# Gather from the unscaled sum with norm-scaled picks, and a separate total buffer

### Which function is being tuned?

```python
x = x + token_mixers(h, ...)             # the "sum" that the kernel keeps in x_sb
h = rms_norm(x, g_ffn)                   # x * rsqrt(mean(x*x) + EPS) * g_ffn
x = x + hier_moe(h, ...)
return rms_norm(x, g_final)

# hier_moe: top group of 4, then top 2 of its 8 experts; combine holds their weights
hid = silu(einsum("td,edf->tef", h, w_gate)) * einsum("td,edf->tef", h, w_up)
y = einsum("tef,efd->td", hid * combine[..., None], w_down)
# T = 256 tokens, d = 2048, 32 experts, f = 512
```

### What does the change do?

Four things change together. The pass of ScalarE that made `h2` is gone. VectorE makes for each pair of experts four small matrices `scaled_pick`, which hold the token's norm factor where `pick` holds 1; the gathers multiply the sum itself (`x_sb`) by them, and read every eighth word of it, where `h2` was contiguous in channels. The expert outputs are added into `total`, which lies where `h2` lay; expert 0 reads `x_sb` and writes `total`. Those words are free until then, and so three pieces of expert 0 (down 0 and 1 there, down 2 in words that the rows of the outputs use later) are loaded once, outside the ring; the ring keeps its 19 slots for the other 381 pieces. Last, the second gate-and-up step of expert 0 moves ahead of the second half of the first gather.

```diff
+HELD_ONCE = {("down", 0, 0): H2, ("down", 0, 1): H2 + 2048, ("down", 0, 2): LATE_ROUNDED + L_HIGH}
...
+RING_PIECES = [p for p in PIECES if p not in HELD_ONCE]
...
 def slot_of(kind, X, q):
-    return PIECES.index((kind, X, q)) % NSLOT
+    if (kind, X, q) in HELD_ONCE:
+        return NSLOT + list(HELD_ONCE).index((kind, X, q))
+    return RING_PIECES.index((kind, X, q)) % NSLOT
...
-        h2 = at(H2, TT, KC, P)
+        total = at(H2, TT, D)
+        scaled_pick = at(LATE + 512, TT, 2, SLOTS)
...
-        g_last = at(SLOT_AT[len(PIECES) % NSLOT], D)
+        g_last = at(EXTRA, D)
...
             sp.wait_ge(chunk_used, CHUNKS)
+            for p in HELD_ONCE:
+                load(p)
             for k in range(2):
                 load_piece(i + k)
             i += 2
             sp.wait_ge(route_pe, 8)
             load_piece(i)
             assert i + 1 == NSLOT
-            for i in range(NSLOT, len(PIECES)):
-                sp.wait_ge(weights_used, used_by(*PIECES[i - NSLOT]))
+            for i in range(NSLOT, len(RING_PIECES)):
+                sp.wait_ge(weights_used, used_by(*RING_PIECES[i - NSLOT]))
                 load_piece(i)
...
+            def tokens(t, c):
+                return x_sb[:, t, 1024 * (c // 8):1024 * (c // 8) + 1024].rearrange("p (q c) -> p c q", c=8)[:, c % 8, :]
...
-                pe.wait_ge(pick_ready, 2 * n + 2)
+                pe.wait_ge(scaled_pick_ready, 4 * n + 4)
                 past(pe, gather_read, 4 * n + k - 1)
-                if n == 0:
-                    pe.wait_ge(route_act, ROUTE_ACT - 2)
...
-                        last = mm(bank(k % 2)[:, (c % 4) * P:(c % 4 + 1) * P].rearrange("p (a b) -> p a b", a=2), h2[:, t, c, :],
-                                  pick[:, t, :, 0, :].bitcast(F32), start=(t == 0), stop=(t == TT - 1))
+                        last = mm(bank(k % 2)[:, (c % 4) * P:(c % 4 + 1) * P].rearrange("p (a b) -> p a b", a=2), tokens(t, c),
+                                  scaled_pick[:, t], start=(t == 0), stop=(t == TT - 1))
...
             gate_and_up(0, 0)
+            gate_and_up(0, 1)
             gather(0, 2)
             gather(0, 3)
             for X in range(NE):
                 n, last_one = X // 2, X == NE - 1
-                gate_and_up(X, 1)
                 if X:
+                    gate_and_up(X, 1)
                     scatter(X - 1, 0)
...
-            act.wait_ge(route_dve, 3)
-            act.wait_ge(chunk_used, CHUNKS)
-            for t in range(TT):
-                for u in range(2):
-                    rline(act_(h2[:, t, 8 * u:8 * u + 8, :], x_sb[:, t, 1024 * u:1024 * u + 1024].rearrange("p (q c) -> p c q", c=8),
-                               ACT.Copy, scale=rstd[:, t:t + 1]))
...
+            def first_picks(n):
+
+                for t in range(TT):
+                    for e in range(2):
+                        ts_(scaled_pick[:, t, e], iota, m_rank[:, t, 2 * n + e:2 * n + e + 1], rstd[:, t:t + 1],
+                            ALU.is_equal, ALU.mult).then_inc(scaled_pick_ready, 1)
...
-                    y = x_sb[:, t, NB * j:NB * j + NB]
-                    stt_(y, bank((7, 3)[g]), m_weight[:, t, column], y, ALU.mult, ALU.add).then_inc(added, 1)
-
+                    c = slice(NB * j, NB * j + NB)
+                    y = total[:, t, c]
+                    stt_(y, bank((7, 3)[g]), m_weight[:, t, column], x_sb[:, t, c] if isinstance(X, int) and X == 0 else y,
+                         ALU.mult, ALU.add).then_inc(added, 1)
+
+            first_picks(0)
             picks(0, slice(0, 2), 2)
...
                     dve.wait_ge(gathered, 4 * n + 4)
+                    first_picks(n + 1)
                     picks(n + 1, slice(2 * n + 2, 2 * n + 4), 2)
                 lower_y(X)
```

More of the change, by code:

```diff
@@ L91 @@
 SMALL_ALL = 16 * 10
-ROUTE_ACT = 15
+ROUTE_ACT = 11
 LG_COPIED, GROUP_MAX, TOP_TWO, MASK_READY, RANK_READ, ROUTE_FLAG = 5, 13, 29, 32, 35, 53
@@ L248, in slot_of @@
 def slot_of(kind, X, q):
-    return PIECES.index((kind, X, q)) % NSLOT
+    if (kind, X, q) in HELD_ONCE:
+        return NSLOT + list(HELD_ONCE).index((kind, X, q))
+    return RING_PIECES.index((kind, X, q)) % NSLOT
 def landed(kind, X, q):
-    return 16 * (PIECES.index((kind, X, q)) // NSLOT + 1)
+    if (kind, X, q) in HELD_ONCE:
+        return 16
+    return 16 * (RING_PIECES.index((kind, X, q)) // NSLOT + 1)
 C_IDENT, C_BEFORE, C_ONES, C_IOTA = 0, 128, 256, 384
@@ L456, in encoder @@
         route_pe, route_dve, route_act = sem("route_pe"), sem("route_dve"), sem("route_act")
-        full = [sem(f"expert_piece_in{i}") for i in range(NSLOT)]
+        full = [sem(f"expert_piece_in{i}") for i in range(NSLOT + len(HELD_ONCE))]
         weights_used = sem("expert_pieces_used")
         pick_ready, ws_turned, ws_ready = sem("pick_ready"), sem("ws_turned"), sem("ws_ready")
+        scaled_pick_ready = sem("scaled_pick_ready")
         gathered, gather_read = sem("gathered"), sem("gather_read")
@@ L526, in again_from @@
         def again_from(s):
-            return len(range(s, len(PIECES), NSLOT))
+            return len(range(s, len(RING_PIECES), NSLOT))
         def piece(kind, X, q):
-            return at(SLOT_AT[slot_of(kind, X, q)], *((D,) if kind == "down" else (4, FE)))
+            where = HELD_ONCE[kind, X, q] if (kind, X, q) in HELD_ONCE else SLOT_AT[slot_of(kind, X, q)]
+            return at(where, *((D,) if kind == "down" else (4, FE)))
         def past(eng, s, n):
@@ L554, in small_loads, with load @@
                     sp.dma_start(w_ab[:, 8 * u:8 * u + 8, :], wi[u, :, :, OFF_AB:OFF_AB + 32]).then_inc(wab_in, 16)
+            def load(p):
+                sp.dma_start(piece(*p), piece_source(*p)).then_inc(full[slot_of(*p)], 16)
             def load_piece(i):
-                sp.dma_start(piece(*PIECES[i]), piece_source(*PIECES[i])).then_inc(full[i % NSLOT], 16)
+                load(RING_PIECES[i])
             def again_target(s):
@@ L606, in _ @@
             assert i + 1 == NSLOT
-            for i in range(NSLOT, len(PIECES)):
-                sp.wait_ge(weights_used, used_by(*PIECES[i - NSLOT]))
+            for i in range(NSLOT, len(RING_PIECES)):
+                sp.wait_ge(weights_used, used_by(*RING_PIECES[i - NSLOT]))
                 load_piece(i)
-            sp.wait_ge(weights_used, used_by(*PIECES[len(PIECES) - NSLOT]))
+            sp.wait_ge(weights_used, used_by(*RING_PIECES[len(RING_PIECES) - NSLOT + (SLOT_AT.index(EXTRA) - len(RING_PIECES)) % NSLOT]))
             sp.dma_start(g_last, g_final.partition_broadcast(P)).then_inc(final_in, 16)
@@ L1079, in gather_again @@
                 pe.wait_ge(pick_ready, 2 * n - NE + 2)
+                pe.wait_ge(scaled_pick_ready, 2 * n + 2)
                 pe.wait_ge(added, 8 * n)
@@ L1082, in gather_again @@
                     for t in range(TT):
-                        last = mm(bank(c // 8)[:, (c % 8) * SLOTS:(c % 8 + 1) * SLOTS], h2[:, t, c, :],
-                                  pick[:, t, 0, 0, :].bitcast(F32), start=(t == 0), stop=(t == TT - 1))
+                        last = mm(bank(c // 8)[:, (c % 8) * SLOTS:(c % 8 + 1) * SLOTS], tokens(t, c),
+                                  scaled_pick[:, t, 0], start=(t == 0), stop=(t == TT - 1))
                 last.then_inc(gathered, 1)
@@ L1398, in _ @@
                     k = 2 * jj + g
-                    act_(junk, x_sb[:, t, NB * k:NB * k + NB], ACT.Square, accum_out=ss_part[:, t, k:k + 1]).then_inc(squared, 1)
+                    act_(junk, total[:, t, NB * k:NB * k + NB], ACT.Square, accum_out=ss_part[:, t, k:k + 1]).then_inc(squared, 1)
                     act.wait_ge(squared, n - 8 * (NE - 1))
@@ L1462, in _ @@
                 pool.wait_ge(added, 8 * (NE - 1) + k + 1)
-                tt_(x_scaled[:, t, c], x_sb[:, t, c], g_last[:, c], ALU.mult).then_inc(x_scaled_in, 1)
+                tt_(x_scaled[:, t, c], total[:, t, c], g_last[:, c], ALU.mult).then_inc(x_scaled_in, 1)
         @block.vector
@@ L1938, in _ @@
                     dve.wait_ge(scatter_done, n + 1)
-                    y = x_sb[:, t, NB * (2 * jj + g):NB * (2 * jj + g) + NB]
+                    y = total[:, t, NB * (2 * jj + g):NB * (2 * jj + g) + NB]
                     stt_(y, bank(pair_banks[g]), m_weight[:, t, NE - 1:NE], y, ALU.mult, ALU.add).then_inc(added, 1)
@@ L1945, in _ @@
                     picks(n, bass.ds(n, 1), 1)
+                    dve.wait_ge(pick_ready, 2 * n - NE + 2)
+                    for t in range(TT):
+                        ts_(scaled_pick[:, t, 0], pick[:, t, 0, 0].bitcast(F32), rstd[:, t:t + 1], None,
+                            ALU.mult).then_inc(scaled_pick_ready, 1)
                     dve.wait_ge(gathered, n + NE + 1)
@@ L1963, in _ @@
             for t in range(TT):
-                stt_(x_sb[:, t, c], x_sb[:, t, c], fin_ss[:, t:t + 1], g_last[:, c], ALU.mult, ALU.mult).then_inc(right_out, 1)
```

(1 more changed line is left out.)

### What did one profiled run look like?

One profiled execution on the slowest core, in us unless ns is written; L12 is line 12 of the kernel. 1 busy time (PEld: TensorE's weight loads), 2 busy tenths in 40 slices (PEclk: granted clock), 3 DMA queues, 4 the chain that ended last, 5 costly groups with the idle time before them and its releaser, 6 DMA issues.

```text
span 1861.2 us, 28783 instructions
## 1 busy us (share of the span) xinstructions
PE 1792.5 (96%) x12183; PEld 1149.6 (62%) x12183; DVE 894.5 (48%) x1495; ACT 545.2 (29%) x899; POOL 71.2 (4%) x48
## 2 busy tenths in 40 slices
PE   7999999999999999999899999999999999999995
PEld 7989999987777787888644344443444433444342
DVE  6875576755656776675323233332333323323233
ACT  5653444534436675454211000000000000000003
POOL 0002020020200000100000000000000000000001
PEclk9999999999999999999999999999999999999998
DMA  6543333333333448675699999999999999999995
GB/s 242 182 160 126 124 118 125 123 115 134 116 127 123 160 158 296 230 286 190 226 422 421 421 421 421 421 421 421 420 421 421 421 421 421 421 420 422 421 421 243
DMA packets 127997, 539.80 MB, mean 290 GB/s; under 512 B 15601, under 2 KB 15867, under 8 KB 78075
## 3 DMA queue, kind: packets, MB, share of 16 engines
q1 hardware_dynamic: 127595, 537.92, 73.5%
q10 hardware_dynamic: 272, 0.01, 0.0%
HBM read 535.80 MB, written 2.10 MB: 289 GB/s over the span
## 4 chain that ended last, share of the span: by engine, by line
PE 44%; DMA 4%; DVE 2%; issue 0%; ACT 0%; SPq 0%; DVEq 0%; ACTq 0%
PE banks L1032 22%; PE banks L1056 11%; PE banks L1018 6%; DMA arena<-in_w_exp_up_dram 4%; PE banks L1073 4%; DVE arena L1904 1%; PE banks L1041 1%; PE banks L1004 0%; ACT arena L1399 0%; SPq L557 0%; DVE arena L1964 0%; DVEq L301 0%; DVE arena L1795 0%; DVE late L1876 0%; DVE arena L1940 0%
## 5 line engine op out<-in xcount | busy, mean ns | idle before, releaser
L666 PE MATMUL banks<-rounded 128*128 128x256 f32 (+1 forms) x1280 | 444.9, 348 | 6.2 <-DVE rounded L1496 6.2
L667 PE MATMUL banks<-rounded 128*128 128x256 f32 (+1 forms) x1280 | 431.5, 337 | 0.0
L668 PE MATMUL banks<-rounded 128*128 128x256 f32 (+1 forms) x1280 | 431.4, 337 | 0.0
L1496 DVE TENSOR_TENSOR rounded<-arena,rounded 128x512 fp32r<-128x512 f32 x480 | 327.6, 710 | 190.0 <-ACT rounded L1183 187.1
L1183 ACT ACTIVATE rounded<-arena 128x512 fp32r<-128x512 f32 x480 | 292.8, 629 | 357.8 <-PE banks L668 340.1
L1032 PE MATMUL banks<-arena 128*64 128x512 f32 x1392 | 367.3, 597 | 2.9 <-DMA arena<-in_w_exp_up_dram 2.8
L1904 DVE SCALAR_TENSOR_TENSOR arena<-banks,arena 128x512 f32<-128x512 f32 x248 | 186.0, 750 | 220.2 <-PE banks L1073 207.3
L666 PEld LDWEIGHTS banks<-rounded 128*128 128x128 f32 x1280 | 243.4, 190 | 41.5 <-issue 8.7
L668 PEld LDWEIGHTS banks<-rounded 128*128 128x128 f32 x1280 | 243.5, 190 | 26.0
L667 PEld LDWEIGHTS banks<-rounded 128*128 128x128 f32 x1280 | 243.8, 190 | 22.6
L1032 PEld LDWEIGHTS banks<-arena 128*64 128x64 f32 x1392 | 108.6, 137 | 182.9 <-issue 181.3
(11 more groups left out here) (273 smaller groups left out, 1170.3 us busy)
## 6 DMA issues: line engine op xcount, KB each, us to landing
arena<-in_w_exp_down_dram SPq DMA_DIRECT2D x90, 1024.0 KB, 26.4
arena<-in_w_in_dram SPq DMA_DIRECT2D x88, 1024.0 KB, 4.9
arena<-in_w_exp_gate_dram SPq DMA_DIRECT2D x87, 1024.0 KB, 26.0
arena<-in_w_exp_up_dram SPq DMA_DIRECT2D x87, 1024.0 KB, 25.5
upper<-in_w_exp_up_dram SPq DMA_DIRECT2D x41, 1024.0 KB, 25.0
upper<-in_w_exp_gate_dram SPq DMA_DIRECT2D x41, 1024.0 KB, 26.1
upper<-in_w_exp_down_dram SPq DMA_DIRECT2D x38, 1024.0 KB, 25.7
arena<-in_w_out_dram SPq DMA_DIRECT2D x16, 1024.0 KB, 5.4
```

Source lines behind the costliest of these rows:

```text
L666: mm(out, lh, rh, start=first, stop=False, skip_group_check=True)
L667: mm(out, lh, rl, start=False, stop=False, skip_group_check=True)
L668: return mm(out, ll, rh, start=False, stop=final, skip_group_check=True)
L1496: tt_(low, unit(m // 4)[:, m % 4, :], high.bitcast(F32), ALU.subtract).then_inc(split_l, 1)
```

### What were the times without the change?

| | |
|---|---|
| median of 3 runs | 1861.08 us |
| the profiled execution, its own time | 1862.95 us |
| its span | 1861.2 us |
| PE (TensorE matmuls) busy | 1792.5 us, 96% |
| DVE (VectorE) busy | 894.5 us, 48% |
| ACT (ScalarE) busy | 545.2 us, 29% |
| DMA, mean over the span | 290 GB/s |
| weights of the experts | 384 pieces of 1 MB |

### What did the forecast say?

The prediction took the DMA stream of expert weights at 421 GB/s as the bound, TensorE close behind. Of a 7.5 us prefetch lead 0.8 us would remain, with no loss from strided loads: likeliest 1860.2 us, range 1855 to 1865 us.

### What happened to the run time?

The edit cost 6.5% of the run time.

The changed kernel takes 1981.60 us (median of 4 runs, 1981.41 to 1983.43) against 1861.59 us for the kernel before in the same comparison: ratio 1.0649, 95% interval 1.0636 to 1.0662. That is 120.0 us slower; 1860.2 us had been predicted.

The account below looks back on a forecast made before the run.

Parts of the forecast that it names:

- a strided load costs no more: Gathers: loading weights with a stride of 8 words was expected to cost 0.11 us each, like contiguous loads; no loss.
- If a strided load cost 0.04 us more, 64 of them a pair would exceed 1.4 us of slack, and the end would be near 1880 us: Gathers, strongest way to the other side: 2.6 us more a pair against roughly 1.4 us slack in each 60 us.
- 0.17 given to "slower": Whole kernel: chance 0.17 of ending slower, beside 0.60 for within 0.2% and 0.23 for faster by over 0.2%.
- DMA sets the end, with TensorE close behind: Experts, 1000 to 1800 us: the weight stream at 421 GB/s sets the end; TensorE is busy 781 of 800 us.
- Three more pieces ahead of the experts give DMA a lead of 7.5 us, and it shrinks to 0.8 us because the ring stays at 19 places: Start of the experts: 3 x 2.49 = 7.5 us lead; places used once, stream pauses until a release, 0.8 us remains.
- 972.8 less 972.1: Start of the experts: before, issued pieces end about 972.8 us; after, the next starts at 970.5 plus about 1.6 us.
- The ScalarE pass and the small VectorE operations lie off the path: Experts: the removed ScalarE pass and four small VectorE operations a pair were claimed to lie off the path.

### Why was the prediction wrong, and which steps of it held?

The main cause of the 120 us is the stride of the weight loads in the gathers: they now take every eighth word of the sum. With the loads of the changed kernel made contiguous and nothing else undone the time was 1859.5 us; with the kernel before given the strided loads and nothing else it was 1982.5 us; the change itself took 1981.6 us.

**The step that failed: "a strided load costs no more".** The prediction took the price of a strided load from transposes with the very same access pattern, 8 in 0.96 us or 0.11 us each, set it beside 0.11 us for a contiguous pass of the gather, and expected no loss. Both readings were right, and the inference from one kind of operation to the other was not. A transpose of 128 words appears in the trace as one load and one pass; a float32 matmul as two of each. With both put side by side in the kernel before, 16 transposes took 1.70 us contiguous and 1.78 us strided, 16 matmuls 3.57 us and 7.59 us. So a strided pass of a matmul costs twice a contiguous one, and a strided transpose tells nothing of it. There was a weak sign: the single load took 191 ns in the strided transposes and 141 ns in contiguous ones, at a granted clock of 1.00 in both. It is weak because a contiguous load of a matmul is recorded with 192 ns too, and keeps its pace.

**The size.** Half a gather has 32 passes and went from 3.77 to 7.82 us, 0.127 us a pass. The 32 experts have 16 gathers of 64 passes: 1024 x 0.127 = 130 us. Two things come off. TensorE had waited 6.9 us for DMA, which now waits for it. And the first half of the first gather was slow already before the change: it took 6.74 us at a granted clock of 0.52; in the changed kernel it took 7.90 us, only 1.2 us more in place of 4.05. 130 - 6.9 - 2.9 = 120 us, which is what was measured. That it fits to the microsecond is partly luck: the sum leaves out that the first gather starts 1.8 us later after the change (910.47 us against 908.71), and small terms of about that size the other way, which were not traced.

**"If a strided load cost 0.04 us more, 64 of them a pair would exceed 1.4 us of slack, and the end would be near 1880 us"** had the right mechanism, and two of its terms were off. The extra was 0.127 us, three times 0.04. And the slack was misread. The 1.4 us in each 60 were the time in which TensorE was idle, 18.75 of 800 us; 13.0 of these were waits for VectorE in the scatters, which are part of TensorE's own round and stayed (16.1 us over all experts before and after). What a slower TensorE could gain back was only its waiting for DMA, 6.9 us in the whole second half. So 0.04 us more would have ended near 1861 + 16 x 2.6 - 6.9, about 1895 us (an estimate from these figures). The 0.17 given to "slower" was too little for a step that rested on one indirect row.

**"DMA sets the end, with TensorE close behind"** was right before the change: DMA ran at 421 GB/s without a pause from 1000 to 1800 us, and a pair's weights take 59.8 us against 57.8 us of TensorE. But the 2.0 us between them were no room that TensorE had in each pair. It began the experts with the ring filled in advance and used up this lead 2.0 us at a time: pairs followed each other at 57.8 us, and it first waited for DMA after 1640 us. That is why the loss shows nearly in full: with 2.0 us of room in every pair the strided loads would have cost 16 x (8.1 - 2.0), about 98 us, and the loss was 120.

**"Three more pieces ahead of the experts give DMA a lead of 7.5 us, and it shrinks to 0.8 us because the ring stays at 19 places"** held in its mechanism. The three pieces did fill the idle time of DMA ahead of the experts (427 GB/s from 900 to 908 us where it was 210), but their places are used once; then the ring was full and DMA paused, as forecast, until TensorE released the next place (share 0.55 from 964 to 972 us, 1.02 before). The lead that was left was more than 0.8 us (the prediction's own 972.8 less 972.1 gives 0.7). With contiguous loads DMA had moved 41.68 MB from 880 to 1000 us where it had moved 40.18 MB before, a lead of 3.6 us at 421 GB/s. The prediction took the release of that place at 970.47 us from the kernel before; it came at 967.31 us, because the first half of the first gather ran at a granted clock of 1.00 and took 3.84 us, not 6.74 us. So it is partly luck that with contiguous loads the kernel took 1859.5 us where 1860.2 had been forecast: 0.8 us of gain had been forecast, and the medians are 2.3 us apart. As a ratio of the runs the change with contiguous loads comes to 0.9991, interval 0.9982 to 1.0000.

**"The ScalarE pass and the small VectorE operations lie off the path"** held as well: the kernel with contiguous loads has the new operations and lacks the pass, and loses nothing.

**The step in the ladder of strides.** With strides of 1, 2, 4 and 8 words in the four quarters of each gather, 208 loads took 24.2, 25.5, 49.5 and 50.8 us. The Trainium skill, in Advanced Engine Details and Errata, section Memory Cachelines, states that SBUF, the on-chip memory in which the sum lies, has lines of 16 bytes and that at least two hits on a line are needed for full rate. The ladder agrees: with 4-byte words a stride of 2 leaves two hits a line and is nearly free, a stride of 4 leaves one and costs the double, and a stride of 8 costs hardly more than that. The transposes do not follow it in their pace, 1.78 us against 1.70 us for 16; why a strided transpose escapes stays open.

### What carries over to other kernels?

Price an access pattern on the same kind of operation that will use it: a strided float32 transpose ran at full pace where a strided float32 matmul took twice as long. When a copy is to be removed, ask what layout it also made; here the pass of ScalarE looked like a mere scaling off the path, and it was what gave TensorE contiguous words 16 times over. Extra places for prefetch that are used only once give no lasting lead: here DMA took three pieces early and then paused until the ring of 19 had a place again. And the room that an engine has is not its idle share: of 18.75 us idle in 800, 13.0 were waits for VectorE in its own round, and the waits for DMA, 6.9 us in the whole second half, were all that a slower TensorE could gain back.

### What did the runs show of the hardware that was not expected?

- Loads of the stationary operand of a float32 matmul keep their pace with every second word (25.5 us for 208, against 24.2 contiguous) and lose half of it with every fourth (49.5 us); every eighth adds little (50.8 us).
- Transposes of float32 with every eighth word keep theirs: 1.78 us for 16, against 1.70 us contiguous, though the single load is recorded as 192 ns against 140 ns.
- The loss does not depend on the buffer or on what is multiplied: 334 ns a load from `h2` with 0/1 matrices and from `x_sb` with scaled ones alike.
- A strided pass loses almost nothing to the lower clock, where a contiguous one loses much. Half a gather with strided loads took 7.90 us with the granted clock at 0.57 for four of these microseconds, and 7.82 us at 1.00; with contiguous loads it took 6.74 us at 0.52 and 3.77 us at 1.00.
